# Opening stage of a decoder layer: modulation sums split over VectorE and TensorE, normalised input straight from x on VectorE

### Which function is being tuned?

```python
mod = (jax.nn.silu(c) @ ada_w[layer] + ada_b[layer])[:, None, :]
sh1, sc1, g1, sh2, sc2, g2 = jnp.split(mod, N_MOD, axis=-1)
h = rms_norm(x, norm1_gain[layer]) * (1 + sc1) + sh1
proj = h @ w_in[layer]        # 2048 x 5664
...                           # two attentions, output projection, SwiGLU
```

### What was edited?

Of the 16 k tiles of a step, VectorE sums only the first 8, into `acc_first` with two pairs of sums that alternate by step. The other 8 are multiplied on TensorE with silu(c) as the moving column, 32 further matmuls of one column each step. The low parts of the first weight chunks move from GpSimd to VectorE, and `xn` is gone: VectorE makes `h1t` from x in one step, ScalarE adds the shift while it makes `hhi`, and VectorE adds it again in `hlo`. The buffers are loaded in the order 0, 2, 1, 3; 2 and 3 wait for TensorE.

```diff
@@ -72,6 +72,7 @@
 T_SB = {0: 0, 1: 512, 3: 896, 2: 1024}
 P_SB = {3: 0, 2: 512, 1: 896, 0: 1152}
 ACW = 256
+FIRST_DVE = 8
 ADA_STEPS = 128
 
 
...
@@ -115,7 +115,7 @@
         w1 = [at(f"w1_{b}", [P, CB, P], F32, RH + 32768 * b) for b in range(2)]
 
         xt0 = at("xt0", [P, KT, S], F32, RQ + 16384)
-        acc_first = at("acc_first", [P, 2, 2 * ACW], F32, RQ + 8192)
+        acc_first = at("acc_first", [P, 4, 2 * ACW], F32, RQ + 49152)
         partial = at("partial", [P, S], F32, RQ + 12288)
         wsmall_hi = at("wsmall_hi", [P, KT, NSMALL], F32R, RQ + 49152)
         wsmall_lo = at("wsmall_lo", [P, KT, NSMALL], F32R, RQ + 51200)
...
@@ -371,10 +371,13 @@
 
             ada_p = A["ada_w"][0].rearrange("(k p) n -> p k n", p=P)
             for j in range(GCH):
-                for s in range(4):
-                    if j >= 1:
-
-                        sp.wait_ge(first_acc, KT * (j - 1) + 4 * (s + 1))
+                for s in (0, 2, 1, 3):
+                    if j >= 1 and s < 2:
+
+                        sp.wait_ge(first_acc, FIRST_DVE * (j - 1) + 4 * (s + 1))
+                    elif j >= 1:
+
+                        sp.wait_ge(first_pe, j)
                     for comp in range(2):
                         c0 = D * comp + ACW * j
                         sp.dma_start(ada_first[s][:, :, comp, :], ada_p[:, 4 * s:4 * s + 4, c0:c0 + ACW]
...
@@ -569,15 +572,25 @@
 
                 def shift_and_scale(j):
 
-                    pe.wait_ge(first_acc, KT * (j + 1))
+                    pe.wait_ge(first_in[2], 32 * (j + 1))
+                    pe.wait_ge(first_in[3], 32 * (j + 1))
                     if j == 0:
+                        pe.wait_ge(silu_done, 1)
                         pe.wait_ge(bank_free[7], 1)
                     if j >= 2:
                         pe.wait_ge(part_out, j - 1)
                     for n in range(2 * CK):
+                        for kk in range(8):
+                            last = mm(PS[:, 7, n:n + 1],
+                                      ada_first[2 + kk // 4][:, kk % 4, n // 2, P * (n % 2):P * (n % 2 + 1)],
+                                      silu_c[:, FIRST_DVE + kk:FIRST_DVE + kk + 1], start=kk == 0, stop=kk == 7)
+                    last.then_inc(first_pe, 1)
+
+                    pe.wait_ge(first_acc, FIRST_DVE * (j + 1))
+                    for n in range(2 * CK):
                         for half in range(2):
-                            last = mm(PS[:, 7, n:n + 1], acc_first[:, half, P * n:P * (n + 1)], ones[:, 0:1],
-                                      start=half == 0, stop=half == 1)
+                            last = mm(PS[:, 7, 4 + n:5 + n], acc_first[:, 2 * (j % 2) + half, P * n:P * (n + 1)],
+                                      ones[:, 0:1], start=half == 0, stop=half == 1)
                     last.then_inc(mod_pe, 1)
 
                 shift_and_scale(0)
...
@@ -1000,16 +1013,9 @@
 
             for j in range(GCH):
                 hi(2 * j)
-                act.wait_ge(mod_ready, j + 1)
-                for k in (2 * j, 2 * j + 1):
-                    act.wait_ge(xn_done, k + 1)
-                    if k >= 4:
-                        act.wait_ge(h_lo, k - 3)
-                    f(h1t[:, k % 4, :], xn[:, k, :], ACT.Identity, bias=mod[:, 0, k:k + 1],
-                      scale=mod[:, 1, k:k + 1]).then_inc(h_full, 1)
                 for k in (2 * j, 2 * j + 1):
                     act.wait_ge(h_full, k + 1)
-                    f(hhi[:, k, :], h1t[:, k % 4, :], ACT.Copy).then_inc(h_hi, 1)
+                    f(hhi[:, k, :], h1t[:, k % 4, :], ACT.Identity, bias=mod[:, 0, k:k + 1]).then_inc(h_hi, 1)
                 hi(2 * j + 1)
             square_tiles(0)
             hi(2 * GCH)
...
@@ -1219,7 +1225,8 @@
             dve.wait_ge(exp_c, 1)
             then(v.tensor_scalar(t16[:, :], t16[:, :], 1.0, None, ALU.add))
             then(v.reciprocal(t16[:, :], t16[:, :]))
-            then(v.tensor_tensor(silu_c[:, :], t16[:, :], par[:, R_C:R_C + KT], ALU.mult))
+            v.tensor_tensor(silu_c[:, :], t16[:, :], par[:, R_C:R_C + KT], ALU.mult).then_inc(silu_done, 1)
+            dve.wait_ge(silu_done, 1)
 
             dve.wait_ge(rx_done, 1)
             dve.wait_ge(consts, 1)
...
@@ -1234,8 +1241,8 @@
 
             def h_low(k):
                 dve.wait_ge(h_hi, k + 1)
-                v.tensor_tensor(hlo[:, k, :], h1t[:, k % 4, :], hhi[:, k, :].bitcast(F32),
-                                ALU.subtract).then_inc(h_lo, 1)
+                v.scalar_tensor_tensor(out=hlo[:, k, :], in0=h1t[:, k % 4, :], scalar=mod[:, 0, k:k + 1],
+                                       in1=hhi[:, k, :].bitcast(F32), op0=ALU.add, op1=ALU.subtract).then_inc(h_lo, 1)
 
             def partial_out(j):
 
...
@@ -1247,38 +1254,61 @@
                     v.tensor_tensor(partial[:, :], PS[:, 7, :], partial[:, :], ALU.add).then_inc(part_out, 1)
 
 
+            def modulation(j):
+
+                dve.wait_ge(mod_pe, j + 1)
+                ks = slice(CK * j, CK * (j + 1))
+                at_j = mod[:, 0:2, ks]
+                then(v.tensor_tensor(at_j, PS[:, 7, 0:2 * CK].rearrange("p (c k) -> p c k", c=2),
+                                     adab[:, 0:2 * KT].rearrange("p (c k) -> p c k", c=2)[:, :, ks], ALU.add))
+                v.tensor_tensor(at_j, PS[:, 7, 2 * CK:4 * CK].rearrange("p (c k) -> p c k", c=2), at_j,
+                                ALU.add).then_inc(mod_ready, 1)
+                dve.wait_ge(mod_ready, j + 1)
+                then(v.scalar_tensor_tensor(out=mod[:, 1, ks], in0=mod[:, 1, ks], scalar=1.0,
+                                            in1=par[:, R_N1 + CK * j:R_N1 + CK * (j + 1)],
+                                            op0=ALU.add, op1=ALU.mult))
+                for k in (2 * j, 2 * j + 1):
+                    if k >= 4:
+                        dve.wait_ge(h_lo, k - 3)
+                    v.scalar_tensor_tensor(out=h1t[:, k % 4, :], in0=xt0[:, k, :], scalar=mod[:, 1, k:k + 1],
+                                           in1=ssf[:, :], op0=ALU.mult, op1=ALU.mult).then_inc(h_full, 1)
+
             for j in range(GCH):
-                for k in range(KT):
+                for k in range(FIRST_DVE):
                     if k % 4 == 0:
                         dve.wait_ge(first_in[k // 4], 32 * (j + 1))
-                    part = acc_first[:, k % 2, :]
+                    part = acc_first[:, 2 * (j % 2) + k % 2, :]
                     src = ada_first[k // 4][:, k % 4, :, :].rearrange("p c n -> p (c n)")
                     if k < 2:
                         v.tensor_scalar(part, src, silu_c[:, k:k + 1], None, ALU.mult).then_inc(first_acc, 1)
                     else:
-                        dve.wait_ge(first_acc, KT * j + k - 1)
+                        dve.wait_ge(first_acc, FIRST_DVE * j + k - 1)
                         v.scalar_tensor_tensor(out=part, in0=src, scalar=silu_c[:, k:k + 1], in1=part,
                                                op0=ALU.mult, op1=ALU.add).then_inc(first_acc, 1)
-                    if k == 11 and j == 0:
+                    if k == 7 and j == 0:
 
                         dve.wait_ge(rb_pe, 1)
                         v.tensor_copy(ssf[:, :], PS[:, 7, :]).then_inc(bank_free[7], 1)
-                    if k == 3 and j >= 1:
-                        h_low(2 * j - 2)
-                        h_low(2 * j - 1)
-                    if k == 11 and j >= 2:
+                        dve.wait_ge(bank_free[7], 1)
+                    if j >= 1:
+                        if k == 1:
+                            lo(2 * j - 2)
+                        if k == 2:
+                            modulation(j - 1)
+                        if k == 4:
+                            h_low(2 * j - 2)
+                            h_low(2 * j - 1)
+                        if k == 7:
+                            lo(2 * j - 1)
+                    if j >= 2 and k == 7:
                         partial_out(j - 2)
 
-                dve.wait_ge(mod_pe, j + 1)
-                ks = slice(CK * j, CK * (j + 1))
-                then(v.tensor_tensor(mod[:, 0:2, ks], PS[:, 7, 0:2 * CK].rearrange("p (c k) -> p c k", c=2),
-                                     adab[:, 0:2 * KT].rearrange("p (c k) -> p c k", c=2)[:, :, ks], ALU.add))
-                v.scalar_tensor_tensor(out=mod[:, 1, ks], in0=mod[:, 1, ks], scalar=1.0,
-                                       in1=par[:, R_N1 + CK * j:R_N1 + CK * (j + 1)],
-                                       op0=ALU.add, op1=ALU.mult).then_inc(mod_ready, 1)
+            lo(2 * GCH - 2)
+            modulation(GCH - 1)
             h_low(KT - 2)
             h_low(KT - 1)
             partial_out(GCH - 2)
+            lo(2 * GCH - 1)
 
             def lo_at(c, j):
                 dve.wait_ge(w_hi, c + j + 1)
...
@@ -1386,7 +1416,6 @@
                 then(v.tensor_scalar(fl2[:, :], fl2[:, :], 1.0, None, ALU.add))
```

(17 more changed lines are left out.)

### What does the profiler show before the change?

One profiled execution on the slowest core, in us unless ns is written; L12 is line 12 of the kernel. 1 busy time (PEld: TensorE's weight loads), 2 busy tenths in 40 slices (PEclk: granted clock), 3 DMA queues, 4 the chain that ended last, 5 costly groups with the idle time before them and its releaser, 6 DMA issues.

```text
span 2498.7 us, 27510 instructions
## 1 busy us (share of the span) xinstructions
PE 2416.4 (97%) x10759; PEld 1965.5 (79%) x10759; DVE 1167.1 (47%) x1570; ACT 703.8 (28%) x1022; POOL 147.3 (6%) x108
## 2 busy tenths in 40 slices
PE   4889999999989999999999999999999999999998
PEld 4667787888767688788888888888888888888887
DVE  5876876576646443443333333333333333333334
ACT  4224334333235332332121222222222222222222
POOL 3341110021001100000000000000000000000000
PEclk8889999999988899999999999999999999999999
DMA  9776682577720043233333333333333333333333
GB/s 320 259 262 228 211 287 93 182 243 261 221 82 1 26 160 101 77 101 93 101 92 100 93 100 93 98 95 97 96 96 97 95 98 94 99 93 100 93 100 101
DMA packets 177100, 327.30 MB, mean 131 GB/s; under 512 B 14337, under 2 KB 59879, under 8 KB 175880
## 3 DMA queue, kind: packets, MB, share of 16 engines
q1 hardware_dynamic: 177032, 326.39, 41.0%
HBM read 317.91 MB, written 8.44 MB: 131 GB/s over the span
## 4 chain that ended last, share of the span: by engine, by line
PE 91%; DVE 6%; issue 2%; DMA 1%; ACT 1%; SPq 0%; ACTq 0%; DVEq 0%
PE PS L557 25%; PE PS L559 25%; PE PS L558 25%; DVE acc_first L1260 3%; PE PS L664 3%; PE PS L688 2%; PE PS L564 2%; PE PS L566 2%; PE PS L565 2%; PE PS L679 1%; PE PS L579 1%; PE PS L790 1%; PE PS L779 0%; PE PS L778 0%; PE PS L537 0%
## 5 line engine op out<-in xcount | busy, mean ns | idle before, releaser
L557 PE MATMUL PS<-hhi,whi 128*128 128x512 f32 x2176 | 856.7, 394 | 11.8 <-DVE hlo L1581 3.9
L558 PE MATMUL PS<-hlo,whi 128*128 128x512 f32 x2176 | 852.9, 392 | 0.0
L559 PE MATMUL PS<-hhi,wlo 128*128 128x512 f32 x2176 | 852.8, 392 | 0.0
L1285 DVE TENSOR_TENSOR wlo<-stage,whi 128x1024 fp32r<-128x1024 f32 x240 | 294.2, 1226 | 860.6 <-ACT whi L962 860.6
L962 ACT ACTIVATE whi<-stage 128x1024 fp32r<-128x1024 f32 x240 | 254.6, 1061 | 1007.3 <-PE PS L559 1007.3
L557 PEld LDWEIGHTS PS<-hhi,whi 128*128 128x128 f32 x2176 | 413.0, 190 | 101.9 <-issue 9.2
L558 PEld LDWEIGHTS PS<-hlo,whi 128*128 128x128 f32 x2176 | 412.9, 190 | 86.5 <-issue 0.7
L559 PEld LDWEIGHTS PS<-hhi,wlo 128*128 128x128 f32 x2176 | 412.3, 189 | 86.5
L1232 DVE TENSOR_TENSOR wlo<-stage,whi 128x1024 fp32r<-128x1024 f32 x128 | 163.9, 1282 | 277.7 <-ACT whi L956 277.6
L956 ACT ACTIVATE whi<-stage 128x1024 fp32r<-128x1024 f32 x144 | 152.5, 1060 | 496.6 <-PE PS L559 399.2
L557 PE MATMUL PS<-ghi,whi 128*128 128x512 f32 x704 | 274.0, 389 | 1.5 <-DVE xT L1605 1.5
(11 more groups left out here) (234 smaller groups left out, 1537.7 us busy)
## 6 DMA issues: line engine op xcount, KB each, us to landing
ada_ring<-in_ada_w SPq DMA_DIRECT2D x128, 512.0 KB, 5.0
stage<-in_ffn_w_gate SPq DMA_DIRECT2D x88, 512.0 KB, 3.6
stage<-in_ffn_w_up SPq DMA_DIRECT2D x88, 512.0 KB, 3.6
stage<-in_ffn_w_down SPq DMA_DIRECT2D x88, 512.0 KB, 3.7
stage<-in_w_in SPq DMA_DIRECT2D x80, 512.0 KB, 6.2
ada_first<-in_ada_w SPq DMA_DIRECT2D x64, 512.0 KB, 5.3
stage<-in_w_out SPq DMA_DIRECT2D x32, 512.0 KB, 3.7
xnat<-in_x SPq DMA_DIRECT2D x4, 1024.0 KB, 8.1
```

Source lines behind the costliest of these rows:

```text
L557: mm(PS[:, b, :], whi[:, slot, kk, cols], rhi, start=start, stop=False)
L558: mm(PS[:, b, :], whi[:, slot, kk, cols], rlo, start=False, stop=False)
L559: return mm(PS[:, b, :], wlo[:, slot, kk, cols], rhi, start=False, stop=stop)
L1285: v.tensor_tensor(wlo[:, j % NW, :, :], stage[:, j % NSTAGE, :, :], whi[:, j % NW, :, :].bitcast(F32), ALU.subtract).then_inc(w_lo, 1)
```

### How fast was the old version?

| | before |
|---|---|
| median of 3 runs | 2504.1 us |
| profiled execution, span | 2498.7 us |
| PE busy, share of the span | 2416.4 us, 97% |
| DVE busy | 1167.1 us, 47% |
| POOL busy | 147.3 us, 6% |
| PE share of the chain that ended last | 91% |
| DVE share of that chain | 6% |
| `acc_first` (L1260) share of that chain | 3% |

### Faster or slower?

New time over old: 1.0228, so slower.

The changed kernel takes 2561.9 us (median of 4 runs, 2559.62 to 2562.86), against 2504.93 us of the kernel before in the same series: a ratio of 1.0228, 95% interval [1.0215, 1.0241], so 57 us slower.

The account below looks back on a forecast made before the run. TensorE was to bound the opening stage: 15.4 us of one-column records, 10.9 us of wide matmuls and 2 us lost made 28.3 us a step, 63 us more in all, shaded to 56: 2560 us, range 2512 to 2582.

Parts of the forecast that it names:

- TensorE would become the bound: Opening stage: TensorE alone needs 20.7 us a step even at full clock, replacing VectorE, with 16.5 us, as pace-setter.
- 80 one-column records a step would take 15.4 us: Each opening-stage step on TensorE: 25 records at 122 ns and 55 at 224 ns, 15.4 us.
- The clock would fall in each long burst: One-column bursts on TensorE in the opening stage: each loses the 2.4 GHz clock after some 3 us.
- Wide matmuls would lose 2 us a step: Wide matmuls behind each burst in the opening stage: 2 us lost a step, on top of 10.9 us at best.
- A step was forecast at 28.3 us: Opening-stage step on TensorE: 15.4 us of one-column records, 10.9 us of wide matmuls and 2 us lost on them.
- h ready at 51 us, end at 258 us: Opening stage: first sums about 48 us, h 3 us later; seven steps of 28 us and 11 us end near 258.
- 63 us, shaded to 56 us for bursts that keep the clock: Opening stage ending near 258 us against 195: 63 us more, lowered to 56 in case bursts keep the clock.
- The other side: Opening stage: clock stays 2.4 GHz, 90 ns a record, 18 us a step, kernel 2497 us; faster by over 0.2%: 0.05.

### Why was the prediction right?

The main cause: the added one-column matmuls on TensorE, which became the engine that sets the pace, and which lost its high clock in each long burst of them. Putting all 16 tiles back on VectorE, with the rest of the change kept but for the order of the loads, took the kernel from 2561.9 to 2498.3 us; the split of the sums alone, put on the kernel before, made it 48.7 us slower; leaving out half of the added matmuls took away 51 of the 57 us; and the same matmuls in four pieces between wide ones ran 22.6 us faster than in one burst, with TensorE busy throughout in both.

**TensorE would become the bound.** It was forecast from some 16.5 us of VectorE work a step before and 20.7 us of TensorE work after, at full clock. (The 16.5 us are a little high: of the 16 steps the profile before has 14 accumulating ones of 1.03 us and 2 plain products of 0.48 us, 15.4 us.) It did: TensorE was busy 80.0 of the 80 us from 100 to 180 us, and VectorE waited 82 us of the stage for its sums.

**80 one-column records a step would take 15.4 us.** They took 13.3 us: in the seven steps whose burst stands between wide matmuls, 69.2 us for 64 records each, and about 3.4 us for the 16 with ones. The term was oversized by 2 us, for two reasons of about the same size: the high clock lasted not 3 us but 4.0 in the mean into a burst, from 2.3 to 5.1, and a record took 106 ns at the high clock and 214 ns at the low one, where 122 and 224 ns had been read from the kernel before.

**The clock would fall in each long burst.** Right, and worth at least the 22.6 us that the run with four pieces got back, of the 49.6 us lost behind the first wide matmul. In the changed kernel the clock was 1.00 up to 122 us and 0.50 from about 122 to 136 us, with TensorE busy all the time. An estimate of the whole cost, from the 106 ns and 122 ns at the high clock and 227 ns from one wide matmul to the next: seven bursts 47.5 instead of 69.2 us, the sums with ones 13.7 instead of 23.9, and 378 wide matmuls 86 instead of about 104. That is some 50 us, and the mean clock of 0.75 over the 198 us gives the same: 99 us at half speed, worth 49. So at the high clock throughout, this stretch would last as long as the 148.1 us of before, and number alone would have cost nothing there. That is worked out, not run: with the same number of matmuls, no more than the 22.6 us of it was got back by any run.

The Trainium skill, page "TensorE: Matmul & The Clock Gate", section "What's actually happening", says that the gate goes by how busy TensorE has been of late, and gives the fall to 1.2 GHz as that of an idle engine. The two levels agree with the 1.00 and 0.50 here; the fall does not go with idle time, since the profile shows TensorE busy for 2.80 of 2.80 us where the clock is 0.50, and what it did before the fall was one-column matmuls only. Here the measurement decides.

**Wide matmuls would lose 2 us a step.** Right: they started every 0.43 us instead of every 0.23 for 4.3 us in the mean of seven steps, which costs 2.0 us. (The 3 us at half clock that the forecast read before would have cost 1.4 us, so its 2 us were a rounding up that fitted.) A step was forecast at 28.3 us and measured at 26.6 us (the first two bursts between wide matmuls lie 27.3 us apart, the first and the last 159.6 us over six steps), and nearly all of the miss is the 2 us of the one-column term.

**h ready at 51 us, end at 258 us.** The first wide matmul came at 56.26 us. What was missed is the load in the path: buffer 1 of the next step stood in the queue behind a load that waits for TensorE's burst. With the old order of the loads it started at 52.29 us and the kernel was 6.1 us faster, 2555.8 us. The end, 254.01 us, was near the forecast of 258, since the shorter steps made up for the later start: two misses of opposite sign.

**63 us, shaded to 56 us for bursts that keep the clock.** How close the forecast of 2560 us came to 2561.9 us is in part luck. No burst kept the clock, and the profiles show the stage 61.9 us longer, as in the sum before the shading. The 57 us are the difference of the medians, and the profiled executions happen to be the fastest before and the slowest after. Unshaded, the forecast would have been 2567 us, 5 us too high.

**The other side** (TensorE no longer idles, so the clock stays up; 90 ns a record; 2497 us) was partly true in its second half: 106 ns. The clock did not stay.

**Not weighed:** with GpSimd quiet an accumulating step on VectorE took 0.75 us instead of 1.03 us. The Trainium skill, page "SBUF — State Buffer", section "Who interferes with whom", says that a VectorE instruction with two SBUF inputs contends with GpSimd instructions that read SBUF; the trace agrees, and more sharply than these means: in the kernel before, the 77 accumulating steps that no GpSimd tensor operation overlaps took 0.74 us, and the 35 that one overlaps 1.64 us in the mean and up to 2.91 us. But it freed an engine that no longer set the pace. With all sums back on VectorE the parts of the change that quiet GpSimd gained 6.8 us; the rest of the freed time went into VectorE and TensorE waiting for each other.

### What carries over to other kernels?

Moving work to the engine that bounds the rest needs its price on that engine, at the clock which it will have there: 8 of 16 tiles took VectorE from 16 accumulating steps to 8, and cost TensorE 64 records of 0.16 us a step, 57 us in all. A one-column record took 106 ns here where one of 512 columns took 227, and behind each long burst of them the clock was halved for what followed as well. If they must be, put them between wide ones in short pieces: 2533 instead of 2556 us here, though still 27 us slower than the kernel before, 2506.5 us. Where one queue serves buffers that two engines release, look which load stands behind a release that its user has nothing to do with: 6 us here. And a gain measured on one part alone need not last beside another: the same parts gained 6.8 us without the split and cost 8.1 us with it.

### What did the hardware show that was not expected?

TensorE's clock fell from 2.4 to 1.2 GHz in the middle of back-to-back one-column matmuls, 2.3 to 5.1 us into each of seven bursts, with no idle time in the profile, and came back 3.0 to 5.8 us into the wide ones behind. The same 16 records in pieces between six wide matmuls each kept it at 2.4 GHz over the 12 us of the step looked at. A 128x128 float32 weight load with one moving column took 106 ns from one record to the next at the high clock and 214 ns at the low one, so twice as long. With only one column to stream this is mostly the loading of the weights, which then follows the clock too; that last step is argued, not shown by itself. An accumulating VectorE step, with two SBUF tiles as inputs, took 0.74 us alone and 1.64 us in the mean when a GpSimd tensor operation overlapped it.
